# A decoder layer on eight cores: second norm from early sums, another order of the output blocks, and one convolution tap moved to ScalarE

## The chip, the cores and the metric

One Trainium2 chip, one program on its 8 NeuronCores. Each core computes 64 of the 512 prompt tokens and one of the 8 decode tokens. The metric is the device time of the slowest core in microseconds (us). TensorE, VectorE, ScalarE, GpSimd and SyncE (SP) are separate engines that work through their own instruction lists and wait on semaphores.

## The reference, cut to what matters

```python
h = modulate(rms_norm(x, g_pre_mix), shift_m, scale_m)
u, q, k, v, z_pool, z_att = split(h @ w_in)
... # pooling branch, three groups of dilated attention, merge
mix = (sigmoid(z_pool) * y_pool + sigmoid(z_att) * y_att) @ w_out
x = x + gate_m * rms_norm(mix, g_post_mix)          # first norm of this stage

h = modulate(rms_norm(x, g_pre_ffn), shift_f, scale_f)   # second norm
hu_ext = concatenate([conv_hist, h @ w_up], axis=1)
hc = b_conv
for j in range(3):                                  # causal depthwise convolution
    hc = hc + hu_ext[:, j:j + T] * w_conv[j]
a, b = split(hc, 2)
ffn = (gelu(a, approximate=True) * b) @ w_down
x = x + gate_f * rms_norm(ffn, g_post_ffn)          # end
```

All in float32. D_MODEL is 1024, D_FF 2816. rms_norm(x, g) = x / sqrt(mean(x^2) + 1e-6) * g.

## The kernel before, in words

The stages run in the order of one list, `STEPS`; each engine walks the list and does its part of every step. On the way there are the projections, attention and pooling; the change touches what comes after them.

Weights. Every 1 MB weight block is loaded into a `raw` buffer by SP, in the order of `LOADS` (the steps, with a few moved by hand), each load issued when the buffer's former user is done. For a float32 product the block is split: ScalarE casts it to `w_hi` (L601), VectorE subtracts to get `w_lo` (L815), and TensorE makes three products per 128 rows of the inner dimension, hi x hi, lo x hi, hi x lo (L1099 to L1101), 12 products per step. There are 3 slots of split weights; `follower` lets ScalarE and VectorE split up to two steps ahead, and a slot is free when the step three before has used it. The `ada` steps (modulation) use unsplit blocks.

Output projection. `mT` is the merged branches transposed, in two halves of four 128-row tiles. Step `("own", "out", n, half)` multiplies half `half` of mT with the weights for output columns 512n to 512n+511; both halves add up in one PSUM bank per n. For half j, TensorE transposes (`("mT", j)`, L1333), ScalarE makes the upper part (L744, L745) and after j = 1 issues two DMAs for gate rows (L748, L749), and VectorE makes the lower part (L1005, L1007). The steps ran: out 0,0; mT 1; out 0,1; out 1,0; out 1,1. After each finished n ScalarE squares the bank with an accumulator (L755); after n = 0 it also loads the Sqrt table with a dummy operation on `seed`.

Norm. VectorE adds the two sums (L831), forms mean plus EPS (L833); ScalarE takes the root (L609); VectorE computes reciprocal and one Newton step (L820 to L826), giving r. Then for each half: t = bank * r * gain (L1013), x = x + t (L1016), and ScalarE squares the new x (L766). The same scalar chain gives the second inverse root, ScalarE loads the Gelu table (L769), VectorE scales x (L1021) and TensorE transposes it (`hT2`, L1341) for VectorE to modulate (L1032 to L1042), ScalarE to cast (L773) and VectorE to subtract (L1046), both lower parts after both halves. TensorE fills the time with the last two ada steps; ScalarE copies their banks (L636) after the norm.

Feed-forward. 11 units n. Steps `("own", "up", n, 0)` and `(..., n, 1)` give 512 columns; ScalarE copies them (L777), TensorE transposes (`huT`, L1348), ScalarE makes the newest tap plus bias for the 64 prompt tokens (`cv`, L785, four operations), then VectorE's `conv`: for the decode column the newest tap (L1057) plus the stored history (L1059), then two taps for the prompt columns (L1061, L1066). ScalarE makes the Gelu (L793), GpSimd the gate product and its split (L589, L590, L593). `huT` n is placed behind up step (n+1, 0), `conv` n behind (n+1, 1), and a split is made two steps ahead. After all up steps come 11 `down` steps and the end: the scalar chain again and per half L1074, L1076 and two output DMAs (L561, L562).

## Time and profile before

| what | value |
|---|---|
| time, median of 2 runs | 450.76 us (450.62 to 450.90) |
| the profiled execution's own time | 450.73 us |
| its span on the slowest core (core 0) | 448.4 us |
| spans of the 8 cores | 441.0 to 448.4 us |
| mean granted TensorE clock of core 0 | 0.956 |
| busy on core 0: TensorE, VectorE, ScalarE, GpSimd | 395.0, 268.6, 233.9, 36.0 us |
| HBM read, written by core 0 | 120.13 MB, 12.28 MB |

The span runs from the first to the last instruction of a core; the time has 2.3 us around it. Rows of the trace name an engine, a line of the kernel, the operation and what it writes and reads. A start is in us from the span's start. What a bracket says is how long the engine was idle before, and what released it. Granted clock 1.00 is 2.4 GHz, 0.50 is 1.2 GHz.

### The profile page before, as it was taken

Reading aid. Unit: us, or ns where it says so; the run is one execution under the profiler, and the core shown is the slowest. Engines: PE = TensorE matmul, PEld = TensorE weight load, DVE = VectorE, ACT = ScalarE, POOL = GpSimd, SP = SyncE. Lnnn points to the kernel's source line nnn. Section 1 sums busy time; section 2 is a strip of 40 time slices with the busy share of each in tenths; the row PEclk is TensorE's granted clock in tenths of the full one; section 3 lists DMA queues with packets and bytes.
Section 4 is the critical chain, followed back from the end, with each engine's and each line's share of the span. In section 5 each row is a group of like instructions: output and inputs, shape, how many; then the busy total and the mean of one; then the engine's idle time right before and its main releaser. Section 6 shows DMA issues by size and latency. Waiting matters only on the chain.

```text
span 448.4 us, 6136 instructions; the slowest of 8 cores (441.0 to 448.4 us)
## 1 busy us (share of the span) xinstructions
PE 395.0 (88%) x2360; PEld 265.1 (59%) x2360; DVE 268.6 (60%) x437; ACT 233.9 (52%) x288; POOL 36.0 (8%) x42
## 2 busy tenths in 40 slices
PE   1968989999997999999989989997939889889993
PEld 1625656586984788765766658763425555555551
DVE  1177463525214222224786875598569899999983
ACT  3444654534124212242838455665466898898751
POOL 0000000000000000000000000000000234433800
PEclk9955999999998999999999999999879999999997
DMA  7999499999999999894999999699999999999601
GB/s 205 335 339 314 144 250 237 296 294 282 283 302 254 299 286 295 252 288 155 274 283 262 281 246 311 231 304 329 322 340 343 345 335 328 333 326 324 207 2 24
DMA packets 17970, 121.73 MB, mean 271 GB/s; under 512 B 3035, under 2 KB 3419, under 8 KB 4723
## 3 DMA queue, kind: packets, MB, share of 16 engines
q1 hardware_dynamic: 17154, 119.75, 88.5%
q10 hardware_dynamic: 788, 1.60, 1.1%
q8 instruction: 19, 0.31, 0.3%
q14 instruction: 9, 0.07, 0.1%
HBM read 120.13 MB, written 12.28 MB: 295 GB/s over the span
## 4 chain that ended last, share of the span: by engine, by line
PE 52%; DVE 14%; DMA 13%; issue 9%; ACT 8%; SPq 2%; POOL 1%; DVEq 0%; ACTq 0%; POOLq 0%
PE bank L1099 10%; PE bank L1196 10%; PE bank L1100 10%; PE bank L1101 10%; DVE w_lo L815 6%; DMA raw<-in_w_v 6%; DMA raw<-in_w_ada 5%; ACT w_hi L601 4%; DMA raw<-in_w_q 3%; PE bank L1170 2%; PE bank L1295 2%; PE bank L1269 2%; PE bank L1184 2%; DVE cv L1061 1%; DVE S L948 1%
## 5 line engine op out<-in xcount | busy, mean ns | idle before, releaser
L815 DVE TENSOR_TENSOR w_lo<-raw,w_hi 128x2048 fp32r<-128x2048 f32 x73 | 166.8, 2296 | 99.6 <-ACT w_hi L601 99.3
L601 ACT ACTIVATE w_hi<-raw 128x2048 fp32r<-128x2048 f32 x73 | 139.7, 1915 | 65.2 <-DMA raw<-in_w_k 17.3
L1099 PE MATMUL bank<-w_hi,h_hi 128*67 128x512 f32 (+1 forms) x168 | 70.4, 419 | 10.7 <-DVE w_lo L815 7.8
L1101 PE MATMUL bank<-w_hi,h_lo 128*67 128x512 f32 (+1 forms) x168 | 67.7, 403 | 0.0
L1100 PE MATMUL bank<-w_lo,h_hi 128*67 128x512 f32 (+1 forms) x168 | 67.6, 402 | 0.0
L589 POOL TENSOR_TENSOR gT_hi<-gm,cv 128x130 fp32r<-128x130 f32 x11 | 21.4, 1943 | 342.2 <-ACT gm L793 342.2
L1099 PEld LDWEIGHTS bank<-w_hi,h_hi 128*67 128x67 f32 (+1 forms) x168 | 27.6, 164 | 31.1 <-issue 21.3
L1101 PEld LDWEIGHTS bank<-w_hi,h_lo 128*67 128x67 f32 (+1 forms) x168 | 27.6, 164 | 12.7 <-issue 0.6
L1196 PE MATMUL bank<-h_hi,w_hi 128*128 128x258 f32 (+1 forms) x160 | 35.0, 284 | 0.0
L1196 PE MATMUL bank<-h_lo,w_hi 128*128 128x258 f32 (+1 forms) x160 | 34.8, 282 | 0.0
L1196 PE MATMUL bank<-h_hi,w_lo 128*128 128x258 f32 (+1 forms) x160 | 34.8, 282 | 0.0
L1100 PEld LDWEIGHTS bank<-w_lo,h_hi 128*67 128x67 f32 (+1 forms) x168 | 27.8, 166 | 11.2 <-issue 1.2
L1099 PE MATMUL bank<-w_hi,own_hi 128*67 128x512 f32 (+1 forms) x72 | 29.6, 412 | 3.1 <-DVE kT L924 2.4
L1100 PE MATMUL bank<-w_lo,own_hi 128*67 128x512 f32 (+1 forms) x72 | 29.1, 403 | 0.0
L1101 PE MATMUL bank<-w_hi,own_lo 128*67 128x512 f32 (+1 forms) x72 | 28.9, 401 | 0.0
L1196 PEld LDWEIGHTS bank<-h_hi,w_hi 128*128 128x128 f32 x160 | 25.7, 189 | 1.9 <-issue 1.7
L1196 PEld LDWEIGHTS bank<-h_hi,w_lo 128*128 128x128 f32 x160 | 25.8, 190 | 0.0
L1196 PEld LDWEIGHTS bank<-h_lo,w_hi 128*128 128x128 f32 x160 | 25.7, 189 | 0.0
L636 ACT ACTIVATE ada_rows<-bank 128x512 f32<-128x512 f32 x12 | 7.0, 593 | 30.4 <-PE bank L1159 16.9
L948 DVE CUSTOM_DVE_ANT_0 S<-bank,mask 67x512 f32<-67x512 f32 (+2 forms) x32 | 16.9, 569 | 6.8 <-PE bank L1269 6.4
L785 ACT ACTIVATE cv<-bank,vec 128x64 f32<-128x64 f32 x44 | 14.2, 404 | 11.5 <-PE bank L1348 11.5
L1099 PE MATMUL bank<-w_hi,gT_hi 128*65 128x512 f32 x44 | 17.4, 396 | 2.0 <-DVE w_lo L815 2.0
(191 smaller groups left out, 526.8 us busy)
## 6 DMA issues: line engine op xcount, KB each, us to landing
raw<-in_w_ada SPq DMA_DIRECT2D x24, 1024.0 KB, 17.5
raw<-in_w_up SPq DMA_DIRECT2D x22, 1024.0 KB, 10.9
raw<-in_w_down SPq DMA_DIRECT2D x11, 1024.0 KB, 8.1
raw<-in_w_z SPq DMA_DIRECT2D x8, 1024.0 KB, 20.5
out_cache<-in_cache SPq DMA_DIRECT2D x18, 414.0 KB, 16.9
raw<-in_w_v SPq DMA_DIRECT2D x6, 1024.0 KB, 13.4
raw<-in_w_q SPq DMA_DIRECT2D x6, 1024.0 KB, 17.3
raw<-in_w_k SPq DMA_DIRECT2D x6, 1024.0 KB, 20.4
```

Source lines behind the costliest of these rows:

```text
L589: mark(pool.tensor_tensor(gT_hi[:, at, :], g, c, ALU.mult))
L601: act.activation(w_hi[n % SLOTS][:, :], raw[BUF[s]][:, :], ACT.Copy).then_inc(hi_act, 1)
L785: ins_ = act.activation(cv[:, n % 3, j, 0:OWN], b[:, j, HALO:HALO + OWN], ACT.Identity, bias=vec[:, V_BC + t:V_BC + t + 1], scale=vec[:, V ...
L815: dve.tensor_tensor(w_lo[n % SLOTS][:, :], raw[BUF[s]][:, :], w_hi[n % SLOTS][:, :].bitcast(F32), ALU.subtract).then_inc(lo_dve, 1)
L948: dve.tensor_tensor_reduce(S[0:M, e, lo:hi], b[0:M, 0:hi - lo], mask[0:M, lo:hi], -1.0, BIG, ALU.add, ALU.min, smax[0:M, e, c:c + 1]).then ...
L1099: pe.matmul(out, hi[:, kt, cols], a, start=first and j == 0, stop=False)
L1100: pe.matmul(out, hi[:, kt, cols], b, start=False, stop=False)
L1101: ins_ = pe.matmul(out, lo[:, kt, cols], a, start=False, stop=last and j == len(kts) - 1)
L1170: ins_ = pe.matmul(b[32 * k:32 * k + 32, :], siluT[:, 4 * h + k, :], raw[BUF[s]][:, 512 * k:512 * k + 512], start=h == 0, stop=h == 1)
L1184: ins_ = pe.matmul(b[:, 2 * j:2 * j + 2], ada_rows[:, ADA_SLOT[n], j * P:(j + 1) * P], fold[:, 0:2], start=True, stop=True)
L1196: last.append(pe.matmul(o[:, 0:cs.stop - cs.start], w, x[:, k, cs], start=k == 0 and j == 0, stop=k == KT - 1 and j == 2))
L1269: last = [pe.matmul(o[0:M, at:at + w], qq[HD * e:HD * e + HD], kk[HD * e:HD * e + HD], start=True, stop=True) for e, o in enumerate(two)]
```

## The change

Order. The output steps run out 0,0; mT 1; out 1,0; out 0,1; out 1,1. The load of up 0,0 is put ahead of both ada loads, not between them; the load of x_rows stays behind the load of out 1,0, which now comes second.

Second norm. With t0 = mix * gain and r the first inverse root, the new x is x + r t0, and the mean of its square is mean(x^2) + r * 2 mean(x t0) + r^2 * mean(t0^2). The three means are taken before r is known: ScalarE squares x after mT 1 (with the Sqrt table load moved there) and t0 when it is made; VectorE makes t0 and the product with x, with an accumulator. Once r is known, a few one-column steps give the second mean. x itself is updated on VectorE for the first 512 columns and on ScalarE and GpSimd for the others; the scaled x likewise on VectorE and ScalarE. The transposes stay.

After the transposes, the lower part of half 0 is made between the two groups of steps of half 1. The decode column's newest tap is made by ScalarE with the prompt's (65 columns instead of 64, bias included), and GpSimd no longer adds the bias to the history. At the end, bank times gain is made before the inverse root is known, and one operation per half is left behind it.

```diff
-    s += [("own", "out", 0, 0), ("mT", 1), ("own", "out", 0, 1), ("own", "out", 1, 0), ("own", "out", 1, 1)]
+    s += [("own", "out", 0, 0), ("mT", 1), ("own", "out", 1, 0), ("own", "out", 0, 1), ("own", "out", 1, 1)]
...
-LOADS.insert(LOADS.index(("ada", NADA - 1)), ("own", "up", 0, 0))
+LOADS.insert(LOADS.index(("ada", LATE)), ("own", "up", 0, 0))
...
-            pool.tensor_tensor(hsc[:, :], hsc[:, :], vec[:, V_BC:V_BC + 2 * FT], ALU.add).then_inc(hsc_ready, 1)
+            pool.wait_ge(step_scaled, 1)
+            pool.tensor_tensor(x_rows[0:M, 512:D], t2_rows[0:M, :], x_rows[0:M, 512:D], ALU.add).then_inc(x1_ready, 1)
...
+            def gained(n):
+                freed(act, ("own", "out", n))
+                act.wait_ge(summed, 2 if n == 0 else 4)
+                act.activation(xn_rows[0:M, 0:512], t_rows[0:M, 512 * n:512 * n + 512], ACT.Square, scale=D ** -0.5,
+                               accum_out=ssum[0:M, 2 + n:3 + n]).then_inc(summed, 1)
...
+                        act.wait_ge(xr_in, 16)
+                        act.activation(xn_rows[0:M, :], x_rows[0:M, :], ACT.Square, scale=D ** -0.5, accum_out=ssum[0:M, 4:5]).then_inc(summed, 1)
+                        act.wait_ge(ones_set, 1)
+
+                        act.activation(seed[:, 0:1], ones[:, 0:1], ACT.Sqrt)
...
                 if kind == "norm":
                     root(2, nrm[0:M, 0:1], nrm[0:M, 1:2])
+                    gained(1)
+                    act.wait_ge(r_known, 1)
+                    act.activation(t2_rows[0:M, :], t_rows[0:M, 512:D], ACT.Identity, scale=nrm[0:M, 5:6]).then_inc(step_scaled, 1)
+                    root(3, nrm[0:M, 0:1], nrm[0:M, 1:2])
+                    act.wait_ge(x1_ready, 1)
+                    act.wait_ge(r2_known, 1)
+                    act.wait_ge(summed, 1)
+                    act.activation(xn_rows[0:M, 512:D], x_rows[0:M, 512:D], ACT.Identity, scale=nrm[0:M, 8:9]).then_inc(xn1_ready, 1)
+                    act.activation(seed[:, 1:2], ones[:, 0:1], ACT.Gelu_apprx_tanh)
                     ahead(i)
...
-                        ins_ = act.activation(cv[:, n % 3, j, 0:OWN], b[:, j, HALO:HALO + OWN], ACT.Identity,
+                        ins_ = act.activation(cv[:, n % 3, j, 0:MO], b[:, j, HALO:HALO + MO], ACT.Identity,
...
+            def gain(n):
+                key, c = ("own", "out", n), slice(512 * n, 512 * n + 512)
+                dve.tensor_tensor(t_rows[0:M, c], bank[BANK[key][0]][0:M, :], gg[0][0:M, c], ALU.mult).then_inc(free(key), 1)
+
+            def times_x(n):
+                c = slice(512 * n, 512 * n + 512)
+                freed(dve, ("own", "out", n))
+                mark(dve.tensor_tensor_reduce(t2_rows[0:M, :], x_rows[0:M, c], t_rows[0:M, c], 2.0 / D, 0.0, ALU.mult, ALU.add, cross[0:M, n:n + 1]))
...
                 if kind == "norm":
...
+                    rows = slice(0, M)
+                    row_root(2, 0, rows, 4)
+                    gain(1)
+                    times_x(1)
+                    row_inverse(2, rows, 5, r_known)
+                    mark(dve.tensor_tensor(cross[rows, 2:3], cross[rows, 0:1], cross[rows, 1:2], ALU.add))
+                    dve.wait_ge(summed, 5)
+                    mark(dve.tensor_tensor(nrm[rows, 2:3], ssum[rows, 2:3], ssum[rows, 3:4], ALU.add))
...
+                    dve.tensor_scalar(nrm[rows, 0:1], nrm[rows, 7:8], EPS, None, ALU.max).then_inc(mean_ready, 1)
+                    dve.scalar_tensor_tensor(x_rows[rows, 0:512], t_rows[rows, 0:512], r, x_rows[rows, 0:512], ALU.mult, ALU.add).then_inc(updated, 1)
+                    row_inverse(3, rows, 8, r2_known)
+                    dve.wait_ge(r2_known, 1)
+                    dve.wait_ge(updated, 1)
+                    dve.tensor_scalar(xn_rows[rows, 0:512], x_rows[rows, 0:512], nrm[rows, 8:9], None, ALU.mult).then_inc(xn_ready, 1)
...
                         dve.tensor_tensor(halo, b[:, :, MO:M], a_f[:, c, 0:1].to_broadcast([P, 4, HALO]), ALU.mult).then_inc(free(("hT2", j)), 1)
+                        if j:
+                            h2_low(0)
...
-                    mark(dve.tensor_tensor(c[:, :, OWN:MO], b[:, :, M - 1:M], vec[:, t0 + 4 * FT:t0 + 4 * FT + 4].unsqueeze(2), ALU.mult))
-                    mine()
                     mark(dve.tensor_tensor(c[:, :, OWN:MO], c[:, :, OWN:MO], hsc[:, 4 * n:4 * n + 4].unsqueeze(2), ALU.add))
...
                 if kind == "end":
...
+                    mark(dve.tensor_tensor(t_rows[rows, 0:512], bank[BANK[("down", 0)][0]][rows, :], gg[1][rows, 0:512], ALU.mult))
+                    row_root(4, 6, rows, 7)
+                    mark(dve.tensor_tensor(t_rows[rows, 512:D], bank[BANK[("down", 1)][0]][rows, :], gg[1][rows, 512:D], ALU.mult))
+                    row_inverse(4, rows, 5)
                     for h in range(2):
                         c = slice(512 * h, 512 * h + 512)
...
+                        dve.scalar_tensor_tensor(t_rows[rows, c], t_rows[rows, c], nrm[rows, 5:6], x_rows[rows, c], ALU.mult, ALU.add).then_inc(y_ready, 1)
```

`gain(0)`, `times_x(0)` and `gained(0)` stand behind step out 0,1 on their engines. `row_root` is now one operation ahead of the root; `row_inverse` is the chain of four behind it.

## Rows read from the trace of the kernel before

**Rows 1.** The page's part 4: shares of the chain that ended last.

```profile
PE 52%; DVE 14%; DMA 13%; issue 9%; ACT 8%; SPq 2%; POOL 1%; DVEq 0%; ACTq 0%; POOLq 0%
```

**Rows 2.** Busy time by stretch: engines (instructions), granted clock, DMA share, GB/s.

```profile
313.20:316.40 3.20, 3.20 (x9) 1.80 (x8) 2.29 (x1) 0.52 (x2) 0.00 (x0) 0.50 1.01 285
366.00:379.00 13.00, 11.81 (x57) 6.89 (x56) 12.76 (x25) 11.02 (x17) 5.36 (x6) 1.00 1.00 332
```

**Rows 3.** Timeline of the output blocks: start, length, engine, line, operation, idle before.

```profile
309.07 0.44 PE L1333 MATMUL bank<-ident,zt 67*128 67x67 f32 x4 [0.69 <-DVE zt L999]
...
311.41 1.91 ACT L601 ACTIVATE w_hi<-raw 128x2048 fp32r<-128x2048 f32 x1 [1.41 <-issue]
...
311.72 0.46 PE L1099 MATMUL bank<-w_hi,mT_hi 128*67 128x512 f32 x1 [2.22 <-DVE mT_lo L1007]
...
316.71 1.28 ACT L759 ACT_TABLE_LOAD   x1
...
318.11 1.90 ACT L601 ACTIVATE w_hi<-raw 128x2048 fp32r<-128x2048 f32 x1
```

**Rows 4.** Timeline of the norm and the first up blocks.

```profile
322.66 0.16 DVE L831 TENSOR_TENSOR nrm<-ssum 67x1 f32<-67x1 f32 x1 [0.32 <-ACT xn_rows L755]
...
324.04 0.75 DVE L1013 SCALAR_TENSOR_TENSOR t_rows<-bank,nrm,gg_m 67x512 f32<-67x512 f32 x1
...
325.54 0.63 ACT L766 ACTIVATE xn_rows<-x_rows 67x512 f32<-67x512 f32 x1 [2.30 <-DVE x_rows L1016]
...
329.75 1.07 ACT L636 ACTIVATE ada_rows<-bank 128x512 f32<-128x512 f32 x2
...
331.87 0.43 ACT L773 ACTIVATE h_hi<-h2f 128x268 fp32r<-128x268 f32 x1 [1.06 <-DVE h2f L1042]
...
333.70 0.66 PE L1099 MATMUL bank<-w_hi,h_hi 128*67 128x512 f32 x1 [2.90 <-issue]
...
338.46 0.79 PE L1099 MATMUL bank<-w_hi,h_hi 128*67 128x512 f32 x1
```

**Rows 5.** Timeline of two units of the feed-forward loop.

```profile
366.25 4.48 DVE L815 TENSOR_TENSOR w_lo<-raw,w_hi 128x2048 fp32r<-128x2048 f32 x2
...
368.68 0.42 PE L1099 MATMUL bank<-w_hi,h_hi 128*67 128x512 f32 x1 [0.67 <-DVE w_lo L815]
...
370.65 0.15 DVE L1057 TENSOR_TENSOR cv<-bank,vec 128x4 f32<-128x4 f32 x1
...
370.84 0.19 DVE L1059 TENSOR_TENSOR cv<-cv,hsc 128x4 f32<-128x4 f32 x1
...
371.46 0.41 PE L1348 MATMUL bank<-ident,hu 67*128 67x67 f32 x4
...
371.91 1.29 ACT L785 ACTIVATE cv<-bank,vec 128x64 f32<-128x64 f32 x4 [1.06 <-PE bank L1348]
...
372.74 4.60 DVE L815 TENSOR_TENSOR w_lo<-raw,w_hi 128x2048 fp32r<-128x2048 f32 x2
...
379.34 2.28 DVE L815 TENSOR_TENSOR w_lo<-raw,w_hi 128x2048 fp32r<-128x2048 f32 x1
```

**Rows 6.** Timeline rows of GpSimd, and of VectorE beside it.

```profile
47.61 0.28 POOL L585 TENSOR_TENSOR hsc<-hsc,vec 128x44 f32<-128x44 f32 x1
...
369.12 1.88 POOL L589 TENSOR_TENSOR gT_hi<-gm,cv 128x130 fp32r<-128x130 f32 x1 [3.56 <-ACT gm L793]
...
370.96 0.41 POOL L590 TENSOR_TENSOR gm<-gm,cv 128x130 f32<-128x130 f32 x1
...
423.37 2.55 DVE L815 TENSOR_TENSOR w_lo<-raw,w_hi 128x2048 fp32r<-128x2048 f32 x1
```

**Rows 7.** Timeline of the end.

```profile
442.85 0.75 DVE L1074 SCALAR_TENSOR_TENSOR t_rows<-bank,nrm,gg_f 65x512 f32<-65x512 f32 x1
...
445.02 0.69 DVE L1076 TENSOR_TENSOR t_rows<-t_rows,x_rows 65x512 f32<-65x512 f32 x1
...
446.26 0.44 SPq L562 DMA_DIRECT2D out_y<-t_rows  x1
```

More of the change, by code:

```diff
@@ L352, in program @@
         smax, nmax, den, rden = new("smax", [2, 4]), new("nmax", [2]), new("den", [2]), new("rden", [2])
-        nrm, ssum = new("nrm", [6]), new("ssum", [6])
+        nrm, ssum, cross = new("nrm", [10]), new("ssum", [8]), new("cross", [4])
         def over(first, end):
@@ L825, in inverse_root, with row_inverse, h2_low @@
                 mine()
[L826 to L827 removed]
+                last = dve.scalar_tensor_tensor(out, t, 1.5, r0, ALU.add, ALU.mult)
+                if known is None:
+                    mark(last)
+                else:
+                    last.then_inc(known, 1)
+                if known is None:
+                    mine()
             def row_root(n, c0, rows, k):
                 dve.wait_ge(summed, k)
[L831 to L834 removed]
+                dve.scalar_tensor_tensor(nrm[rows, 0:1], ssum[rows, c0:c0 + 1], EPS, ssum[rows, c0 + 1:c0 + 2], ALU.add, ALU.add).then_inc(mean_ready, 1)
+            def row_inverse(n, rows, out, known=None):
+                inverse_root(n, nrm[rows, 0:1], nrm[rows, 1:2], nrm[rows, 3:4], nrm[rows, 4:5], nrm[rows, out:out + 1], known)
+            def gain(n):
[5 more added lines that the diff above has]
+                mark(dve.tensor_tensor_reduce(t2_rows[0:M, :], x_rows[0:M, c], t_rows[0:M, c], 2.0 / D, 0.0, ALU.mult, ALU.add, cross[0:M, n:n + 1]))
+            def h2_low(j):
+                c = slice(4 * j, 4 * j + 4)
+                dve.wait_ge(h2_hid, j + 1)
+                dve.tensor_tensor(h2_lo[:, c, :], h2f[:, c, :], h2_hi[:, c, :].bitcast(F32), ALU.subtract).then_inc(h2_lod, 1)
             def gains(dst, scale0, g0, ks):
@@ L1007, in _ @@
                     dve.scalar_tensor_tensor(mT_lo[:, c, MO:], b[:, :, 0:HALO], 0.5, mT_hi[:, c, MO:].bitcast(F32), ALU.mult, ALU.subtract).then_inc(free(st), 1)
-                if kind == "norm":
-                    dve.wait_ge(xr_in, 16)
-                    row_root(2, 0, slice(0, M), 2)
-                    for h in range(2):
-                        c, key = slice(512 * h, 512 * h + 512), ("own", "out", h)
-                        dve.scalar_tensor_tensor(t_rows[0:M, c], bank[BANK[key][0]][0:M, :], nrm[0:M, 5:6], gg[0][0:M, c],
-                                                 ALU.mult, ALU.mult).then_inc(free(key), 1)
-                        freed(dve, key)
-                        dve.tensor_tensor(x_rows[0:M, c], x_rows[0:M, c], t_rows[0:M, c], ALU.add).then_inc(updated, 1)
-                    dve.wait_ge(updated, 2)
-                    row_root(3, 2, slice(0, M), 4)
-                    for h in range(2):
-                        c = slice(512 * h, 512 * h + 512)
-                        dve.tensor_scalar(xn_rows[0:M, c], x_rows[0:M, c], nrm[0:M, 5:6], None, ALU.mult).then_inc(xn_ready, 1)
+                if st == ("own", "out", 0, 1):
+                    full(dve, st[:3])
+                    dve.wait_ge(summed, 2)
+                    gain(0)
+                    dve.wait_ge(xr_in, 16)
+                    times_x(0)
+                    mark(dve.tensor_scalar(cross[0:M, 3:4], ssum[0:M, 4:5], 1.0, EPS, ALU.mult, ALU.add))
@@ L1042, in _ @@
                         dve.tensor_scalar(halo, halo, halo_on[:, 0:1], None, ALU.mult).then_inc(h2_ready, 1)
-                    for j in range(2):
-                        c = slice(4 * j, 4 * j + 4)
-                        dve.wait_ge(h2_hid, j + 1)
-                        dve.tensor_tensor(h2_lo[:, c, :], h2f[:, c, :], h2_hi[:, c, :].bitcast(F32), ALU.subtract).then_inc(h2_lod, 1)
+                    h2_low(1)
                 if kind == "conv":
```

51 lines of the change are left out of this document (23 added, 28 removed).

## The prediction

> **What bounds the kernel now.** I began with the page: its chain that ended last is mostly TensorE, then VectorE, with DMA a modest share [rows 1]. A mean over stages with different limits does not price this edit, so I read three places in order of time: the output blocks and the norm behind them (timeline, 305 to 339 us), one period of the feed-forward loop (366 to 380), and the end (441 to 447).
>
> Output blocks: TensorE finishes its transposes of the second half at 309.51 and then waits until 311.72 for the lower part of that half [rows 3]. Afterwards its granted clock is 0.50 (1.2 instead of 2.4 GHz) for 3.2 us, in which it starts a product each 0.43 us [rows 2]; at full clock twelve products take 371.46 - 368.68 = 2.78 us, 0.23 each [rows 5]. Norm: from VectorE's first scalar step at 322.66 to the first up-projection product at 333.70 TensorE has nothing that the chain needs, so it is a latency chain that hops between VectorE and ScalarE; the second up block starts at 338.46 [rows 4]. Call 322.66 M; the second block is at M+15.80.
>
> Feed-forward: VectorE is busy 12.76 of 13 us, TensorE 11.81, ScalarE 11.02 [rows 2]. VectorE looks like the bound, with one pair of w_lo subtractions and one convolution per unit. The reader should see one thing more: the pair takes 4.48 us once and 4.60 the next time [rows 5]. The longer pair contains a wait. Its second subtraction needs a w_hi cast that ScalarE makes only after the four cv operations, and these wait for TensorE's transposes (371.46), which stand behind a block that waited for the first subtraction of the pair before (366.25, product at 368.68) [rows 5]. So two loops share the stage: VectorE's own order, 372.74 - 366.25 = 6.49 us per unit, and the loop through TensorE and ScalarE, 379.34 - 366.25 = 13.09 for two units, 6.545 each, which holds two subtractions and only one convolution.
>
> **Output blocks, new order.** Block (1,0) needs only the first half of mT, so it fills the wait: 309.51 to 312.29, and (0,1), whose data is there at 311.72, follows until 315.07. The last block needs its own split weights. Ahead of that split, ScalarE now has the square of x (1024 columns) and the Sqrt table load. ScalarE's 268 columns took 0.43 us and its 2048 took 1.91 [rows 3, 4], so 0.83 ns a column and about 1.06 us; with the accumulator read about 1.2. Table load and seed: 316.71 to 318.11, 1.40 [rows 3]. The cast thus moves from 311.41 to 314.0, ends 315.9, VectorE's subtraction (2.29) ends 318.2, and TensorE starts at 318.35: a new wait of 3.3 us replaces the old one of 2.2. At full clock the block ends at 321.1 against 321.7 before (last product end, M less about 1.0); with all twelve products at 0.43 it ends at 323.5. The rows show half clock once behind a shorter wait [rows 2, 3], so I take six slow products, +1.2, end 322.35: M moves +0.65, say +0.7. Bounds: at full clock only -0.15, as ScalarE and VectorE are still busy with the other half's square and product until then; all slow, +1.8. What is queued behind the moved ScalarE work is that cast alone; x_rows was loaded long before. The load of up (0,0) moves ahead of two ada loads in SP's queue, and x_rows moves with block (1,0). I cost this at nothing: the ada products that use those loads run after the last output block, and were that lead gone it would cost one load's time, some 3 us at the loop's pace of two loads in 6.5 us. POOL's and ScalarE's own DMA issues stay where they are.
>
> On the table load, the trace shows 1.28 us with the seed right behind it [rows 3]. The Trainium skill, "ScalarE: Activation LUTs", section "What ACT_TABLE_LOAD costs", adds a drain of about 1380 ns to each switch, which speaks against moving a switch ahead of a needed cast; by it the sum would be 1.4 us worse, by the row it is as above.
>
> **Norm, from the new M.** One scalar step fewer ahead of the root (0.19). But VectorE now puts the second half's gain (0.69, as a two-operand step in rows 7) and its product with x (0.77, the same and an accumulator read, an estimate) between root and inverse, so r comes at M+2.5 instead of M+1.38 (324.04 - 322.66) [rows 4]. Then ScalarE scales the step of the second half (0.63 for such 512 columns [rows 4], M+3.15), GpSimd adds it to x, and VectorE runs five scalar steps of 0.19 (M+3.5), the update of the first half (0.75, as the same kind in rows 7), and the second inverse (0.76, four such steps). GpSimd's 512-column add is in no row. Its 44-column one took 0.28 and a 130-column one 0.41 [rows 6], so 1.5 ns a column and 1.0 us; by columns alone 0.41 x 512/130 = 1.6. I take 1.0, M+3.25 to M+4.25. GpSimd and VectorE get in each other's way where both read two operands from memory: a 130-column product takes 1.88 beside a running subtraction, and a subtraction takes 2.55 instead of 2.29 beside GpSimd steps [rows 5, 6]. So I let VectorE's update wait for the add: M+4.25 to 5.0, the inverse to 5.8. The Trainium skill, "SBUF — State Buffer", section "SBUF: two separate sides", calls the port pair the two engines share an exclusive lock held for a whole instruction; by that rule the 0.75 us are lost, as in my sum; without it they are not.
>
> From M+5.8: ScalarE scales the second half (0.63), loads the Gelu table with its seed (1.40) and copies two ada banks (1.07, as before [rows 4]), M+9.1. Before, the first h2_hi cast stood at 331.87, M+9.21 [rows 4], so this queue on ScalarE eats what the early sums save on VectorE. The first lower part is now made right away, so up (0,0) starts at M+10.1 instead of M+11.04 (333.70) [rows 4]. That does not reach the end: the second block needs its subtraction, behind half 1's additions (0.85 before as well), its cast (0.43) and a weight cast (1.91), M+13.3, then 2.29, M+15.6, start M+15.7. That is -0.1 against M+15.80. Without the wait for GpSimd it is -0.85; with all of up (0,0) at half clock TensorE is the later one and it is +0.3.
>
> **Convolution.** The removed VectorE product costs 370.84 - 370.65 = 0.19 us [rows 5]; ScalarE's four cv operations go from 64 to 65 columns, nothing. VectorE's loop falls to 6.30 a unit, the other one to (13.09 - 0.19)/2 = 6.45. The later loop rules: 0.10 per unit for ten units, and 0.19 in the last, 1.1 us. Bounds: 11 x 0.19 = 2.1 if VectorE's loop were the only one, 0 if the wait simply grows. Two 1 MB loads per 6.45 us are needed and nothing on ScalarE or TensorE there waits for one, so DMA takes no part.
>
> **End.** Both gain products no longer need r. The first hides under the last products, the second (0.69) runs beside the root and delays the inverse by about 0.25 net of the saved scalar step (0.19). Then each half is one step of 0.75 instead of two. Before: first step 442.85, second half out at 445.02 + 0.69 = 445.71, last issue 446.26 [rows 7]. After: steps at 443.11 and 443.83, outputs 443.86 and 444.58; four issues follow about 0.5 apart (446.26 stands 0.55 behind 445.71) without a wait from 443.9, the last starting at 445.45: -0.8. Bounds -1.1 (VectorE's own saving) and -0.5.
>
> **Sum.** +0.7 - 0.1 - 1.1 - 0.8 = -1.3 us. The profiled execution took 450.73 us (span 448.4 and 2.3 around it), the median is 450.76. Forecast 449.4.
>
> **Rivals.** (a) The norm does better: the clock stays full behind the new wait and GpSimd's add disturbs nobody: -0.15 - 0.85 - 1.1 - 0.8 = -2.9, 447.8. For it: the wait may fall so that the clock holds; against: rows 2 and 6 show both effects. Chance 0.16. (b) The convolution pays in full, 1.0 more: 448.4. Against it is the 4.60 us pair. Chance 0.14. (c) The last output block runs wholly at half clock: 1.1 more, 450.5. For it: the new wait is longer than the old one. Chance 0.13. (d) Slower: GpSimd's add sits on the chain between the two roots, since VectorE's update and ScalarE's scaling both stand behind it. Each us beyond the assumed 1.0 is lost in full, so it decides from 2.3 us. If it scales like the 1.88 us row it takes 1.88 x 512/130 = 7.4 us, total +5.1, 455.8. Against: those rows wait for a w_lo subtraction, none runs at this point. Chance 0.07. (e) The convolution edit does not do what it says, as the loop through ScalarE keeps its length: 450.5. Chance 0.04. (f) The moved table load costs more than its row, bounded by one further load of 1.28: 450.7, chance 0.02; this is where the Trainium skill's rule named above would lead. The forecast keeps 0.44.
>
> **Numbers.** The range reaches from (a) to (c) with 0.2 to 0.4 us beside them for the profile's own rounding, 447.6 to 450.9; it leaves out (d) and the outer edges, under 2 in 10. About 2% (9 us) is what a measurement of this kernel can tell from no change; only a case like (d), larger still, leaves that band. Faster by over 2% 0.02, within 0.95, slower 0.03.
>
> **What would show it.** The last output block's first product about 3.3 us after the block before, at a clock below 1 in part; GpSimd's add near 1.0 us with VectorE's update starting at its end; first up block about M+10.1, second about M+15.7; two units of the feed-forward loop in 12.9 us with every pair now holding a wait for the cast; the last y issue 0.8 us earlier measured from the last product. I am wrong if the pairs close up to 4.48 (b), or if the add takes over 2.3 us (d).

## The result and the profile after

The changed kernel takes 449.0 us (median of 11 runs) against 451.17 (10 runs) for the kernel before; the ratio is 0.9954 with the interval 0.9943 to 0.9965, half a per cent faster, inside the 2% that the prediction calls no change. Some executions of every kernel run in a slower state, with one die at a lower granted clock; they count in the medians (up to 481.71 us before, 477.84 after, 464.83 in one of the two with the old end, 453.98 to 463.78 in three of the eight with all six moves) but not in the ratios, and no profile here is of one. Its profiled execution took 448.44 us, with spans of 439.2 to 446.2 us; the slowest core is now core 4, where it was core 0.

One core against another is a poor comparison here: the last transposes before the output blocks start anywhere between 301.7 and 309.1 us on the eight cores of the kernel before, in a part that the change leaves alone. So I cut each core's trace at four points, took the stretches' means over the eight cores of the one profiled execution of each kernel, and counted from T, the start of the transposes of the second half of mT. M is as in the prediction, the norm's first scalar step.

| kernel | T to M | M to second up block | second up block to last product | last product to end | T to end |
|---|---|---|---|---|---|
| before | 13.49 | 16.04 | 101.91 | 8.10 | 139.54 |
| after | 13.39 | 15.21 | 101.61 | 7.16 | 137.36 |
| difference | -0.10 | -0.83 | -0.30 | -0.94 | -2.18 |
| forecast | +0.7 | -0.1 | -1.1 | -0.8 | -1.3 |

The time came out 0.4 us from the forecast of 449.4 and the sum of the stages within 0.9 us of its sum, but not by its own terms: three of the four are off by 0.7 to 0.8 us, and two of these errors pull against the third. That the total is so close is in part luck.

The page of the kernel after, part 4, beside [rows 1]: ScalarE has gained two points, VectorE one.

```profile
PE 51%; DVE 15%; DMA 11%; ACT 10%; issue 9%; SPq 1%; POOL 1%; ACTq 1%; DVEq 0%; POOLq 0%
```

**Output blocks.** Timeline of the kernel after, core 4, beside [rows 3]; "ACTq" is a DMA issue in ScalarE's queue.

```profile
307.69 0.44 PE L1380 MATMUL bank<-ident,zt 67*128 67x67 f32 x4 [0.69 <-DVE zt L1030]
307.93 0.42 PE L1146 MATMUL bank<-w_hi,mT_hi 128*67 128x512 f32 x1
...
308.55 1.37 ACTq L757 DMA_DIRECT2D brows_f<-in_g_rows  x1
...
309.97 1.06 ACT L759 ACTIVATE xn_rows<-x_rows 67x1024 f32<-67x1024 f32 x1 [1.35 <-issue]
...
311.14 1.28 ACT L762 ACT_TABLE_LOAD   x1
...
312.43 0.20 ACT L762 ACTIVATE seed<-ones 128x1 f32<-128x1 f32 x1
312.54 3.69 ACT L603 ACTIVATE w_hi<-raw 128x2048 fp32r<-128x2048 f32 x2
...
314.47 4.49 DVE L827 TENSOR_TENSOR w_lo<-raw,w_hi 128x2048 fp32r<-128x2048 f32 x2 [4.18 <-ACT w_hi L603]
...
316.91 0.67 PE L1146 MATMUL bank<-w_hi,mT_hi 128*67 128x512 f32 x1 [3.21 <-DVE w_lo L827]
```

The first product now starts 0.24 us behind the start of the transposes instead of 2.65, and the wait has moved to the last block: 3.21 us for its lower weights. The reader follows it upward: lower weights behind the cast at 312.54, cast behind the table load and the square, and the square behind a DMA issue of 1.37 us that nothing showed before. Two stretches of the same core, the wait and what follows it, beside the first of [rows 2]: seven products at half clock.

```profile
313.40:316.90 3.50, 0.30 (x2) 0.02 (x1) 2.43 (x2) 3.41 (x4) 0.00 (x0) 0.94 0.99 275
316.90:319.93 3.03, 3.02 (x7) 1.66 (x8) 2.89 (x3) 0.34 (x1) 0.00 (x0) 0.50 0.98 296
```

**Norm.** Timeline of the kernel after, core 4, where M is 322.00, beside [rows 4].

```profile
324.64 0.21 DVE L1060 SCALAR_TENSOR_TENSOR nrm<-nrm,cross 67x1 f32<-67x1 f32 x1
...
324.96 1.81 DVE L1063 SCALAR_TENSOR_TENSOR x_rows<-t_rows,nrm,x_rows 67x512 f32<-67x512 f32 x1
324.97 1.26 POOL L587 TENSOR_TENSOR x_rows<-t_rows,x_rows 67x512 f32<-67x512 f32 x1 [275.68 <-ACT t_rows L774]
...
330.60 0.43 ACT L785 ACTIVATE h_hi<-h2f 128x268 fp32r<-128x268 f32 x1
...
331.60 0.66 PE L1146 MATMUL bank<-w_hi,h_hi 128*67 128x512 f32 x1 [2.79 <-issue]
...
337.33 0.79 PE L1146 MATMUL bank<-w_hi,h_hi 128*67 128x512 f32 x1
```

First up block at M+9.60 on every core (11.10 before, in the mean), second at M+15.33 here.

**Feed-forward.** Timeline of the kernel after, core 4, beside [rows 5]; the second fence is from the view of a tile, one line's operations, with the shortest, median and longest in ns.

```profile
364.93 4.48 DVE L827 TENSOR_TENSOR w_lo<-raw,w_hi 128x2048 fp32r<-128x2048 f32 x2
...
367.77 1.91 POOL L591 TENSOR_TENSOR gT_hi<-gm,cv 128x130 fp32r<-128x130 f32 x1 [3.54 <-ACT gm L805]
369.33 0.38 DVE L1102 TENSOR_TENSOR cv<-cv,hsc 128x4 f32<-128x4 f32 x1
369.63 0.85 DVE L1104 SCALAR_TENSOR_TENSOR cv<-bank,vec,cv 128x64 f32<-128x64 f32 x4
...
371.42 4.62 DVE L827 TENSOR_TENSOR w_lo<-raw,w_hi 128x2048 fp32r<-128x2048 f32 x2
...
378.04 4.48 DVE L827 TENSOR_TENSOR w_lo<-raw,w_hi 128x2048 fp32r<-128x2048 f32 x2
```

```profile
L1102 DVE TENSOR_TENSOR cv<-cv,hsc x11: 157/381/431, 349.9 to 415.3; 128x4 f32<-128x4 f32 x11
```

One operation is gone, and two units still take 378.04 - 364.93 = 13.11 us (13.09 before). The addition of the history, now the first operation behind the pair, takes 0.38 us instead of 0.19 [rows 5]. It ends as GpSimd's product does, 0.02 to 0.03 us behind it in all 80 units in which the two meet (ten on each core).

The product's 1.91 us are mostly a wait of its own. It starts inside the second subtraction of the pair and ends 0.27 to 0.33 us after that subtraction: in all 88 units of this kernel, and in all 88 of every other kernel here, whether it takes 1.10 us or 2.55. So VectorE's own subtraction holds GpSimd up, GpSimd goes next, and the addition waits for it. Starting the product earlier within the subtraction would not change that.

**End.** Timeline of the kernel after, core 4, beside [rows 7]: one step per half, the last issue at 444.02. The last product started at 439.10, so the issue stands 4.92 us behind it; before it was 5.93, from 440.33 to 446.26.

```profile
441.68 1.41 DVE L1123 SCALAR_TENSOR_TENSOR t_rows<-t_rows,nrm,x_rows 65x512 f32<-65x512 f32 x2
...
444.02 0.44 SPq L564 DMA_DIRECT2D out_y<-t_rows  x1
```

### The profile page after: what moved, and what is told of

Its sections match the earlier page's. It is cut to its first block, busy times and chain, and to the rows that moved or that the text cites. A ratio compares the mean times of both kernels' runs of the same rounds, so it can differ in the third digit from the quotient of the medians.

```text
span 446.2 us, 6138 instructions; the slowest of 8 cores (439.2 to 446.2 us)
## 1 busy us (share of the span) xinstructions
PE 393.7 (88%) x2360; PEld 264.7 (59%) x2360; DVE 269.6 (60%) x430; ACT 236.1 (53%) x292; POOL 36.8 (8%) x42
## 4 chain that ended last, share of the span: by engine, by line
PE 51%; DVE 15%; DMA 11%; ACT 10%; issue 9%; SPq 1%; POOL 1%; ACTq 1%; DVEq 0%; POOLq 0%
PE bank L1243 10%; PE bank L1146 10%; PE bank L1148 10%; PE bank L1147 10%; DVE w_lo L827 8%; DMA raw<-in_w_q 6%; ACT w_hi L603 5%; DMA raw<-in_w_ada 5%; PE bank L1217 2%; PE bank L1316 2%; PE bank L1231 2%; PE bank L1342 1%; DVE cv L1104 1%; DVE S L979 1%; ACT cv L797 1%
## 5 line engine op out<-in xcount | busy, mean ns | idle before, releaser
L1146 PE MATMUL bank<-w_hi,h_hi 128*67 128x512 f32 (+1 forms) x168 | 70.1, 418 | 10.1 <-DVE w_lo L827 7.4
L591 POOL TENSOR_TENSOR gT_hi<-gm,cv 128x130 fp32r<-128x130 f32 x11 | 21.3, 1933 | 62.7 <-ACT gm L805 62.7
L587 POOL TENSOR_TENSOR x_rows<-t_rows,x_rows 67x512 f32<-67x512 f32 x1 | 1.3, 1257 | 275.7 <-ACT t_rows L774 275.7
L797 ACT ACTIVATE cv<-bank,vec 128x65 f32<-128x65 f32 x44 | 14.3, 406 | 11.4 <-PE bank L1398 11.4
```

The costliest lines, as they stand in the source:

```text
L591: mark(pool.tensor_tensor(gT_hi[:, at, :], g, c, ALU.mult))
L797: ins_ = act.activation(cv[:, n % 3, j, 0:MO], b[:, j, HALO:HALO + MO], ACT.Identity, bias=vec[:, V_BC + t:V_BC + t + 1], scale=vec[:, V_W ...
L1146: pe.matmul(out, hi[:, kt, cols], a, start=first and j == 0, stop=False)
```

## Experiments on the convolution

The experiments ran in three groups, each with the kernel before beside it: 450.25 us beside the first four (tap back, no addition, square behind splits, old order), 449.53 beside the next four (addition between, cast ahead, no GpSimd addition, all six moves), 448.89 beside the last two (order alone, old end). The changed kernel was not run again there, so it is compared by its ratio and by the stages. A kernel that was timed once has no ratio; there only the stages count.

Theory after the result: the addition (L1102) reads two operands from SBUF and so cannot run while GpSimd's gate product of 1.9 us (L591) runs; in the kernel before, the removed operation, which reads the transposes' PSUM bank, filled exactly that time. Rival: it was VectorE's order or TensorE's loop that simply absorbed the 0.19 us, whatever the addition takes.

**The tap back on VectorE** (all else as changed).

```diff
-    ins_ = act.activation(cv[:, n % 3, j, 0:MO], b[:, j, HALO:HALO + MO], ACT.Identity,
+    ins_ = act.activation(cv[:, n % 3, j, 0:OWN], b[:, j, HALO:HALO + OWN], ACT.Identity,
...
+    mark(dve.tensor_tensor(c[:, :, OWN:MO], b[:, :, M - 1:M], vec[:, t0 + 4 * FT:...].unsqueeze(2), ALU.mult))
+    mine()
```

> The changed kernel with only the convolution edit undone: the decode column's newest tap is again a VectorE product ahead of the history add, bias on GpSimd. Theory A (port): in the changed kernel the history add, which reads two operands from SBUF, stands behind GpSimd's gate product (0.38 us instead of the 0.16 of its first, undisturbed run), so the removed 0.19 us bought nothing. Then the unit of the feed-forward loop stays at 6.54 to 6.56 us and the time is that of the changed kernel, within 0.4 us: ratio to the kernel before about 0.995. Theory B (my prediction's second loop): the edit was worth 1.1 us, units go from what they are now by +0.10, ratio about 0.998. Rival C (VectorE's own order is all): +2.1 us, ratio about 1.000.

Measured: 447.31 us, ratio to before 0.9948 (0.9924 to 0.9972), the same as the changed kernel. Its timeline, core 0:

```profile
359.03 4.48 DVE L829 TENSOR_TENSOR w_lo<-raw,w_hi 128x2048 fp32r<-128x2048 f32 x2
...
361.88 1.91 POOL L593 TENSOR_TENSOR gT_hi<-gm,cv 128x130 fp32r<-128x130 f32 x1 [3.54 <-ACT gm L807]
...
363.43 0.16 DVE L1104 TENSOR_TENSOR cv<-bank,vec 128x4 f32<-128x4 f32 x1
363.62 0.19 DVE L1106 TENSOR_TENSOR cv<-cv,hsc 128x4 f32<-128x4 f32 x1
```

The pair ends at 363.51. The operation that reads PSUM starts on time although GpSimd is still at work until 363.79; the addition behind it starts as GpSimd gets out of the way and takes 0.19. The period, from one unit's first prompt tap to the next one's, is 6.56 us, as in both other kernels; from the second up block to the last product 101.87 against 101.61, nearly all of it ahead of the first convolution. That 0.26, a little more than kernels with the same loop differ by (below), is the whole of what moving the tap brings. In the changed kernel GpSimd's product ends at 367.77 + 1.91 = 369.68 and the addition, begun at 369.33, at 369.71.

**No addition of the history.** The decode token's two older taps are left out.

```diff
-    mark(dve.tensor_tensor(c[:, :, OWN:MO], c[:, :, OWN:MO], hsc[:, 4 * n:4 * n + 4].unsqueeze(2), ALU.add))
```

> The changed kernel without the history add in the convolution (the decode token's convolution leaves out its two older taps). Theory A: the operation that collided with GpSimd is gone, the first prompt tap reads PSUM and starts 0.2 us earlier behind the pair of subtractions, 6.54 becomes 6.45 us a unit if the loop through TensorE and ScalarE is the next bound (13.09 - 0.19 for two), so about 1.0 us faster than the changed kernel. If VectorE's own order were the only bound, 6.34 us a unit and 2.2 us. If neither (the loop is bound by ScalarE or GpSimd), 6.54 stays.

Measured: 445.2 us, 0.9899 (0.9869 to 0.993), period 6.41. Timeline, core 0, the second pair of two units:

```profile
365.63 2.28 DVE L827 TENSOR_TENSOR w_lo<-raw,w_hi 128x2048 fp32r<-128x2048 f32 x1
...
368.24 2.29 DVE L827 TENSOR_TENSOR w_lo<-raw,w_hi 128x2048 fp32r<-128x2048 f32 x1 [0.33 <-ACT w_hi L603]
```

So the 0.38 us on VectorE did bound one loop. Behind it stands the other loop of the prediction: the wait for the cast is now 0.33 us in every second unit.

**The addition between the two groups of taps.** Same arithmetic, other place.

```diff
-    mark(dve.tensor_tensor(c[:, :, OWN:MO], c[:, :, OWN:MO], hsc[...].unsqueeze(2), ALU.add))
     for j in range(4):
         mark(dve.scalar_tensor_tensor(c[:, j, 0:OWN], b[:, j, 1:1 + OWN], ...))
+    mark(dve.tensor_tensor(c[:, :, OWN:MO], c[:, :, OWN:MO], hsc[...].unsqueeze(2), ALU.add))
```

> The changed kernel with the history add put between the two groups of prompt taps instead of ahead of both. Theory (port): the first taps read PSUM and need not wait, so they start 0.2 us earlier behind the pair; the add then meets either a free port (0.16 us) or GpSimd's next product (up to 0.4). Units between 6.41 (as without the add) and 6.56; I expect about 6.49, 0.7 us faster. If the add costs by its place in VectorE's order alone, 6.56 stays.

Measured once: 445.53 us, period 6.44. The addition takes 0.15 us there. Timeline, core 0:

```profile
365.91 1.86 POOL L591 TENSOR_TENSOR gT_hi<-gm,cv 128x130 fp32r<-128x130 f32 x1 [3.32 <-ACT gm L805]
...
367.42 0.85 DVE L1103 SCALAR_TENSOR_TENSOR cv<-bank,vec,cv 128x64 f32<-128x64 f32 x4
...
368.19 0.16 DVE L1104 TENSOR_TENSOR cv<-cv,hsc 128x4 f32<-128x4 f32 x1
```

The taps, which read PSUM, run beside GpSimd's product (until 367.77) at their usual 0.85 us for four, and by the time the addition comes the product is over.

**The weight cast ahead of the four cv operations**, to free the second loop.

```diff
                 if kind == "huT":
+                    ahead(i + 1)
                     n = st[1]
```

> The changed kernel with one move on ScalarE: the weight cast that stood behind the four cv operations of a unit now stands ahead of them. The run without the history add showed 12.80 us for two units, with VectorE waiting 0.33 us for a cast in every second one. Theory (two loops): the loop through TensorE, cv and the cast is cut by about 1.6 us for two units and ceases to rule; VectorE's own order rules in every unit, 6.48 us (the units of the changed kernel that hold no wait), so every pair of subtractions takes 4.48 and a unit 6.48 instead of 6.56: 0.8 us faster than the changed kernel, ratio to before about 0.994. Rival: cv comes 1.9 us later and holds up the convolution or the Gelu: a unit of 6.56 or more.

Measured: 445.0 us, 0.9898 (0.9867 to 0.9929), period 6.50. Timeline, core 0: from the second unit on every pair is 4.48 us long and holds no wait, and they are 6.49 or 6.54 us apart, which is VectorE's own order.

```profile
358.56 4.48 DVE L828 TENSOR_TENSOR w_lo<-raw,w_hi 128x2048 fp32r<-128x2048 f32 x2
...
362.96 0.38 DVE L1103 TENSOR_TENSOR cv<-cv,hsc 128x4 f32<-128x4 f32 x1
...
365.05 4.48 DVE L828 TENSOR_TENSOR w_lo<-raw,w_hi 128x2048 fp32r<-128x2048 f32 x2
```

The ten periods give 0.6 us; another 1.24 comes ahead of the first prompt tap, which starts 11.29 us behind the second up block instead of 12.53. I had not expected that part: it makes 1.84 us where 0.8 were forecast.

## Experiments on the output blocks

Theory: the square of x and the table load, ahead of the last block's weight cast, cost what the new order saves. Rival: the order itself saves little, because the wait only moves.

**Square and table load behind the splits.**

```diff
-                        act.wait_ge(xr_in, 16)                 # in step mT 1
-                        act.activation(xn_rows[0:M, :], x_rows[0:M, :], ACT.Square, ...)
-                        act.activation(seed[:, 0:1], ones[:, 0:1], ACT.Sqrt)
+                    if n == 0:                                 # in step out n,1
+                        act.wait_ge(xr_in, 16)
+                        act.activation(xn_rows[0:M, :], x_rows[0:M, :], ACT.Square, ...)
+                        act.activation(seed[:, 0:1], ones[:, 0:1], ACT.Sqrt)
```

> The changed kernel with the square of x and the Sqrt table load moved on ScalarE from behind mT 1 to behind the casts for out 1,1 and up 0,0. Theory: the 2.8 to 3.6 us that TensorE waits ahead of its last output block come from ScalarE's queue alone (DMA issue, 1.06 + 0.19 + 1.28 + 0.11 us, then the cast and VectorE's subtraction). Then the last block follows the third with under 0.3 us, at full clock, and from the transposes of the second half to the norm's first scalar step it is about 10.3 to 10.6 us instead of 12.6 to 14.3: 2.5 to 3.5 us faster, ratio to before about 0.988. Rival: the other half's square, product and the up 0,0 split then come last on VectorE and hand back all but 1 us.

Measured: 444.75 us, 0.9879 (0.9849 to 0.9909). T to M is 11.00 us instead of 13.39, less of a gain than the 10.3 to 10.6 expected. Timeline, core 0: the cast now stands at T+1.55, against T+4.06 on the same core of the changed kernel and T+4.85 on core 4.

```profile
306.45 0.44 PE L1380 MATMUL bank<-ident,zt 67*128 67x67 f32 x4 [0.69 <-DVE zt L1030]
308.00 3.72 ACT L603 ACTIVATE w_hi<-raw 128x2048 fp32r<-128x2048 f32 x2 [0.62 <-issue]
...
311.62 1.04 ACT L762 ACTIVATE xn_rows<-x_rows 67x1024 f32<-67x1024 f32 x1
...
314.95 0.40 PE L1148 MATMUL bank<-w_hi,mT_lo 128*67 128x512 f32 x1
...
315.67 0.63 ACT L616 ACTIVATE xn_rows<-t_rows 67x512 f32<-67x512 f32 x1 [0.82 <-DVE t_rows L855]
...
316.48 0.59 ACT L767 ACTIVATE xn_rows<-bank 67x512 f32<-67x512 f32 x1
...
317.20 0.15 DVE L848 SCALAR_TENSOR_TENSOR nrm<-ssum 67x1 f32<-67x1 f32 x1 [0.66 <-ACT xn_rows L767]
```

From one product of TensorE to the next, the gap ahead of the last block is 0.26 to 1.18 us (2.8 to 3.6 in the changed kernel), and no product of the block is at half clock. What is left of the gap follows ScalarE's second DMA issue, which takes 0.51 to 1.41 us on the eight cores.

The rival had its part. TensorE's last product ends at 315.35, but M stands 1.85 us behind it (1.84 to 1.89 on the eight cores); before, and with the new order alone (below), it is 0.82. The rows show what is in between: the first bank's product with the gain is squared on ScalarE ahead of the second bank's own square (315.67, 316.48), which the root needs. So the early sums, moved behind the splits, hand back 1.03 us here, and as much with all six moves (1.92 to 1.94 us).

**The old order in the changed kernel.**

```diff
-    ... ("mT", 1), ("own", "out", 1, 0), ("own", "out", 0, 1), ...
+    ... ("mT", 1), ("own", "out", 0, 1), ("own", "out", 1, 0), ...
```

> The changed kernel with the output blocks in their old order (0,0; mT 1; 0,1; 1,0; 1,1), all else as changed. Theory: the new order filled TensorE's wait of 2.2 us behind the transposes, and the moved square and table load made one of 2.8 to 3.6 us ahead of the last block; in the old order three blocks stand between, so the moved work is covered, the wait of 2.2 us is back, and the stretch from the transposes to the first scalar step stays 12.0 to 13.8 us: same time within 0.5 us. Rival: the order itself is worth its 2.2 us, and this kernel is 2 us slower.

Measured once: 445.76 us, T to M 14.03 us, just above the expected 12.0 to 13.8; T to end 137.60 against 137.36. As the rest of the change stands, the new order is worth 0.64 us in its own stage, and the 0.24 in all are no more than kernels with the same code differ by.

**The new order in the kernel before**, nothing else.

```diff
-    ... ("mT", 1), ("own", "out", 0, 1), ("own", "out", 1, 0), ...
+    ... ("mT", 1), ("own", "out", 1, 0), ("own", "out", 0, 1), ...
```

> The kernel before with the new order of the output blocks and nothing else, so the Sqrt table load still stands behind the first finished bank and ScalarE is free for the cast of out 1,1. Theory: the order alone fills TensorE's 2.2 us behind the transposes and opens no new wait, so from these to the norm's first scalar step it is about 10.8 us instead of 13.5 (12.0 to 14.8), some 2.5 us faster than before, ratio about 0.994; in the changed kernel that gain went into ScalarE's queue. Rival: TensorE's time there is bounded by something else, and it stays above 12.5 us.

Measured: 445.11 us against 448.89, 0.9924 (0.9897 to 0.9951). T to M is 9.88 us, 3.61 less than before and 0.9 better than expected, with no product at half clock on any of the eight cores. Before, 7.4 products of the three blocks were slow in the mean, each by 0.20 us: so 2.41 us of the gain are the filled wait (0.24 instead of 2.65), and some 1.5 the half clock that used to follow it, less what is left of a gap ahead of the last block. Timeline, core 0 (T is 304.87):

```profile
306.28 3.82 ACT L601 ACTIVATE w_hi<-raw 128x2048 fp32r<-128x2048 f32 x2 [0.48 <-issue]
...
311.61 1.28 ACT L759 ACT_TABLE_LOAD   x1
...
314.47 0.15 DVE L831 TENSOR_TENSOR nrm<-ssum 67x1 f32<-67x1 f32 x1 [1.75 <-ACT xn_rows L755]
```

This one exchanged pair of steps brings 3.2 us from T to end, more than the whole change with its 2.2. It gives 0.36 back in the norm: the second up block stands at M+16.40 instead of 16.04, since more of the first one runs at half clock (core 5, a product each 0.43 us through all of it; core 0 before, for two thirds of it).

## Experiments on the norm and the end

**No GpSimd addition:** VectorE updates both halves of x, ScalarE's scaling of the step goes.

```diff
-            pool.wait_ge(step_scaled, 1)
-            pool.tensor_tensor(x_rows[0:M, 512:D], t2_rows[0:M, :], x_rows[0:M, 512:D], ALU.add)...
...
+    dve.scalar_tensor_tensor(x_rows[rows, 512:D], t_rows[rows, 512:D], r, x_rows[rows, 512:D], ALU.mult, ALU.add).then_inc(x1_ready, 1)
```

> The changed kernel with the second half of x updated on VectorE in one step, without ScalarE's scaled copy and GpSimd's add. Theory (port): the first update no longer takes 1.81 us but 0.75, two of them 1.45, so from the norm's first scalar step to the first up block it is 0.35 us less (9.6 to 9.25) although VectorE does more; rival: VectorE's extra step adds 0.75 us, since the 1.81 us were something else.

Measured once: 446.2 us; first up block at M+9.18 on every core instead of 9.60. Timeline, core 0:

```profile
318.40 0.74 DVE L1059 SCALAR_TENSOR_TENSOR x_rows<-t_rows,nrm,x_rows 67x512 f32<-67x512 f32 x1
...
319.05 0.74 DVE L1060 SCALAR_TENSOR_TENSOR x_rows<-t_rows,nrm,x_rows 67x512 f32<-67x512 f32 x1
```

Two updates in a row end 1.39 us after the first began; the one that shares the time with GpSimd takes 1.81. The second engine makes this step slower.

**The old end in the changed kernel.**

```diff
-    mark(dve.tensor_tensor(t_rows[rows, 0:512], bank[BANK[("down", 0)][0]][rows, :], gg[1][rows, 0:512], ALU.mult))
...
-    dve.scalar_tensor_tensor(t_rows[rows, c], t_rows[rows, c], nrm[rows, 5:6], x_rows[rows, c], ALU.mult, ALU.add)
+    mark(dve.scalar_tensor_tensor(t_rows[rows, c], bank[...][rows, :], nrm[rows, 5:6], gg[1][rows, c], ALU.mult, ALU.mult))
+    dve.tensor_tensor(t_rows[rows, c], t_rows[rows, c], x_rows[rows, c], ALU.add)
```

> The changed kernel with the end as before (both gain products behind the inverse root, two steps per half). Theory: the end is the one part that the prediction sized in full, from the last product's start 8.1 us again instead of 7.15, all other stretches as in the changed kernel; the prediction's bounds for it were 0.5 to 1.1 us. Rival: part of the 0.95 us is the clock or the output DMA's landing, and less than 0.8 comes back.

Measured: the profiled execution took 449.0 us; from the last product to the end 8.02 us against 7.16 (8.10 before). The trace gives the new end 0.86 us.

## Everything together

Six moves on the changed kernel: square and table load behind the splits; addition of the history between the taps; cast ahead of cv; no GpSimd addition; the two DMA issues for gate rows from ScalarE's queue to SP's; the Gelu table loaded behind the first copy of an up block instead of inside the norm. The last two were not run alone.

```diff
+                if st == ("ada", NADA - 1, 1):          # on SP
+                    full(sp, ("own", "pa", 1))
+                    sp.dma_start(brows[0:PADROWS, :, :], gate_rows(2)).then_inc(brow_in, 16)
+                    sp.dma_start(brows_f[0:PADROWS, :, :], gate_rows(3)).then_inc(browf_in, 16)
...
+                    if n == 0:                          # on ScalarE, behind the copy of up 0
+                        act.activation(seed[:, 1:2], ones[:, 0:1], ACT.Gelu_apprx_tanh)
```

> The changed kernel with six moves: square and Sqrt table load behind the two casts, the two gate-row DMAs issued by SP instead of ScalarE, the cast ahead of cv, the history add between the taps, no GpSimd add in the norm, the Gelu table load behind the first copy of an up block. From the theories: transposes to first scalar step 10.6 us (13.4 in the changed kernel), from there to the second up block 14.6 (15.2), a unit about 6.35 (6.56), the end 7.15. Sum about 5.5 us below the changed kernel, ratio to before 0.983. Rivals: the units stay at 6.5 because the add meets GpSimd in its new place (3.8 us only), or DMA becomes the bound at two loads per 6.35 us.

Measured: 439.45 us against 449.53, ratio 0.9765 (0.9735 to 0.9794). It beats both kernels, by more than expected: T to end is 7.2 us shorter than in the changed kernel, not 5.5, as a unit takes 6.27 us instead of 6.35 and the first convolution comes 0.9 us earlier. Timeline, core 0:

```profile
355.07 4.48 DVE L825 TENSOR_TENSOR w_lo<-raw,w_hi 128x2048 fp32r<-128x2048 f32 x2
...
358.13 1.70 POOL L593 TENSOR_TENSOR gT_hi<-gm,cv 128x130 fp32r<-128x130 f32 x1 [3.48 <-ACT gm L803]
...
359.47 0.85 DVE L1102 SCALAR_TENSOR_TENSOR cv<-bank,vec,cv 128x64 f32<-128x64 f32 x4
...
360.24 0.15 DVE L1103 TENSOR_TENSOR cv<-cv,hsc 128x4 f32<-128x4 f32 x1
...
361.33 4.48 DVE L825 TENSOR_TENSOR w_lo<-raw,w_hi 128x2048 fp32r<-128x2048 f32 x2
```

The stretches of all kernels, as in the first table:

| kernel | T to M | M to second up block | to last product | period | to end | T to end |
|---|---|---|---|---|---|---|
| before | 13.49 | 16.04 | 101.91 | 6.56 | 8.10 | 139.54 |
| after | 13.39 | 15.21 | 101.61 | 6.56 | 7.16 | 137.36 |
| tap back | 13.55 | 15.37 | 101.87 | 6.56 | 7.15 | 137.93 |
| no history addition | 13.65 | 15.13 | 99.87 | 6.41 | 7.14 | 135.79 |
| addition between taps | 13.21 | 15.19 | 100.38 | 6.44 | 7.12 | 135.90 |
| cast ahead of cv | 13.31 | 15.25 | 99.77 | 6.50 | 7.16 | 135.50 |
| square behind splits | 11.00 | 15.06 | 101.49 | 6.56 | 7.15 | 134.70 |
| old order | 14.03 | 14.98 | 101.45 | 6.56 | 7.14 | 137.60 |
| order alone | 9.88 | 16.40 | 101.94 | 6.56 | 8.10 | 136.32 |
| no GpSimd addition | 13.22 | 15.01 | 101.67 | 6.56 | 7.12 | 137.03 |
| old end | 13.64 | 15.20 | 101.63 | 6.56 | 8.02 | 138.49 |
| all six moves | 10.70 | 14.56 | 97.79 | 6.27 | 7.13 | 130.19 |

One profiled execution stands behind each row. Seven kernels share their code from T to M (after, tap back, no history addition, addition between taps, cast ahead of cv, no GpSimd addition, old end) and lie between 13.21 and 13.65 there; five share the feed-forward loop of the changed kernel and lie between 101.45 and 101.67. Smaller differences than these say nothing.

Two moves are worth more together than apart. In the ten periods the addition between the taps brings 1.2 us, the cast 0.6, and the kernel with both, whose other four moves leave the period alone as far as they were run alone, 3.0. That is what two loops of nearly the same length do: either edit alone lays the other loop bare.

## Why the prediction was right or wrong

**Output blocks: mechanism right, size off by 0.8.** The wait of 3.3 us ahead of the last block was forecast, and core 4 shows 3.21, with seven slow products against six forecast and M at T+14.31 against 13.59 + 0.7 = 14.29. That match is luck: the other cores stand at T+12.63 to 13.79. I built on a row of core 0, the cast at 311.41 with an idle time of 1.41 [rows 3], and added the square and the table load to it. That idle time is the second DMA issue in ScalarE's queue, 1.38 us on that core, the longest of the eight, and hidden before. In the kernel after it takes 0.77 us in the mean, and core 4 has again the longest, 1.37. That is 0.6; and only 3.9 products of the last block are slow in the mean and not six, which is 0.4. Together they are a little more than what separates T+14.29 from the mean of T+13.39. Instead of 3.3, the eight cores idle 2.4 to 3.2 us there, 2.6 in the mean. Why some cores keep the full clock behind the same wait stays open.

The prediction priced the new order as a trade of two waits and did not ask what it would be worth without the moved square. The runs show the interaction: -3.61 us in this stage alone, -0.64 beside the rest of the change.

**Norm: order of events right, size off by 0.7, for the better.** First up block M+9.60 against 10.1 forecast, second M+15.21 against 15.7. GpSimd's addition took 1.26 us, not 1.0, and VectorE's update did wait for it as assumed (1.81 against 0.74 alone), ending at M+4.77 against 5.0. Of the half us, 0.2 are a slip in the sum, where 5.8 + 0.63 + 1.40 + 1.07 are 8.9 and not 9.1. The rest comes from small overlaps: r stands at M+2.14 instead of 2.5, since an operation that does not need the one ahead starts up to 0.08 us before that one ends, the product with x took 0.69 and not 0.77, and the sum had added full durations with some air between. The other 0.24 us is the core again: the forecast compared with core 0's M+15.80, where the mean of before is 16.04. Rival (a) said that the norm would do better, because GpSimd would disturb nobody; it does disturb, so its gain came by another way.

**Convolution: the failed step.** "VectorE's loop falls to 6.30 a unit, the other one to (13.09 - 0.19)/2 = 6.45": the period stayed at 6.56, and the whole edit brings 0.26 to 0.30 us instead of 1.1. The step took the 0.19 us from the product's start to the addition's as time saved, and let the addition keep its own 0.19 [rows 5]. But the addition cannot end before GpSimd's product, which ends 0.27 to 0.33 us behind the pair with or without the edit. The removed operation ran beside that; without it the addition waits, and the taps start 0.22 us behind the pair's end in both kernels (369.63 - 369.41 after; before, the first tap starts at 370.95 and the pair ends at 370.73). The forecast named the bound, "0 if the wait simply grows", but looked for the growing wait at the cast, not here. The row that shows the effect, 1.88 us for GpSimd's product beside a subtraction, was in [rows 6] and was used for the norm only; it is a wait for the subtraction, not a slower product. The two-loop picture itself held: 6.41 us a unit without the addition and 6.27 with both loops shortened, against 6.45 and 6.30 in the forecast. Rival (b), all of 0.19 per unit, is refuted by the period; what rival (e) said of the total of this edit is nearly what happened, but with a cause that it did not name.

**End: right to 0.14 us, one term off.** 0.94 us against 0.8, of which the run with the old end shows 0.86. Between the last product and the first step there are 2.58 us after and 2.53 before, so the net delay is 0.05 and not the 0.26 of the sum (443.11 - 442.85); against the old end's 2.45, which has the saved scalar step too, it is 0.13.

**Rivals (c), (d), (f).** At most eight of twelve products of the last block ran slow (c). GpSimd's addition took 1.26 us, below the 2.3 from which it decides (d); the 1.88 us that (d) scaled up to 7.4 were mostly a wait, which has nothing to do with the number of columns. The table load took 1.28 us with the seed starting 0.01 us behind it, 312.43 against 311.14 + 1.28, and so neither rival (f) nor the drain that the Trainium skill ("ScalarE: Activation LUTs", section "What ACT_TABLE_LOAD costs") adds is seen here.

## What to carry to other kernels

A short operation's duration can be the end of someone else's work, and that work's duration can be a wait for the operation ahead: before an edit removes the neighbour, look at when the other engine's operation ends, and behind what. Price a reordering together with the work moved into its slack, and run each alone, for here one exchanged pair of steps brought 3.2 us and the full change 2.2. Build a stage's forecast on the mean of the eight cores, and look into an idle time marked "issue" for a DMA issue before something is queued behind it.

## What the runs showed of the hardware

- VectorE and GpSimd shut each other out where both read two operands from SBUF, down to four columns: 0.38 us for an addition of 4 columns that ended 0.02 us behind GpSimd's product, 0.15 without it; 1.81 instead of 0.74 for 512 columns. VectorE operations with one operand in PSUM kept their time beside it (0.16, and 0.85 for four taps). It holds both ways: a GpSimd product of 130 columns that began inside a subtraction took up to 2.55 us and ended 0.27 to 0.33 us behind it. The Trainium skill ("SBUF — State Buffer", section "SBUF: two separate sides") calls the shared port an exclusive lock; the trace agrees.
- GpSimd's addition of 67 x 512 values took 1.26 us; VectorE's update of as many, with the scaling in it, takes 0.74.
- A DMA issue in ScalarE's queue behind another one took 0.44 to 1.62 us, differing from core to core in one execution; on SP's queue the same two issues disappeared from the path (T to M 10.69 to 10.72 us on all eight cores, where it had been 10.70 to 11.56 with the square behind the splits).
- From one profiled execution to the other T moves by up to 7 us on one core and by up to 2.3 in the mean, in kernels whose code up to there is nearly the same; a gain of 1 us is seen in a stage long before it is seen in the time.
